# Poolings moved into the first projection, the compressing products split in two, silu and sigmoid from the exponential, and filling work redistributed

**Profile.** How to read it: one execution, slowest core, us unless ns; L and a number is a source line. 1 busy time by engine, 2 the same in 40 slices (tenths; PEclk the granted TensorE clock), 3 DMA queues, 4 the chain that set the end, 5 groups by cost and what they waited for, 6 DMA issues and landing times.

```text
span 1560.0 us, 21485 instructions
## 1 busy us (share of the span) xinstructions
PE 1530.2 (98%) x7704; PEld 1233.1 (79%) x7704; DVE 905.6 (58%) x1446; ACT 576.7 (37%) x885; POOL 211.4 (14%) x263
## 2 busy tenths in 40 slices
PE   9999999999999999999999999999999999999997
PEld 7876676788888888888788888777888888888885
DVE  6138666465666666333775753346566888887333
ACT  5234466444333333222326523236444233222221
POOL 2557212100000000000002462141100000000000
PEclk9999999999999999999999999999999999999998
DMA  6623112242322323222222351252432233223221
GB/s 209 224 75 101 62 42 89 109 146 86 106 94 94 105 85 126 93 93 78 94 95 102 112 149 41 96 209 82 147 123 95 94 96 101 99 94 120 93 93 72
DMA packets 58244, 164.72 MB, mean 106 GB/s; under 512 B 11952, under 2 KB 12344, under 8 KB 58048
## 3 DMA queue, kind: packets, MB, share of 16 engines
q1 hardware_dynamic: 52928, 158.07, 30.5%
q10 hardware_dynamic: 5248, 5.74, 1.2%
HBM read 148.83 MB, written 14.96 MB: 105 GB/s over the span
## 4 chain that ended last, share of the span: by engine, by line
PE 91%; DVE 3%; ACT 2%; DMA 2%; issue 1%; SPq 0%; POOL 0%; DVEq 0%; ACTq 0%
PE banks L1724 27%; PE banks L1725 26%; PE banks L1726 26%; PE banks L1823 2%; PE banks L1834 2%; PE banks L1865 2%; DMA X<-in_x 1%; ACT w_hi L803 1%; PE banks L2144 0%; PE banks L2108 0%; PE banks L2135 0%; PE banks L2124 0%; PE banks L2097 0%; PE banks L2064 0%; DMA w_raw<-in_w_mix 0%
## 5 line engine op out<-in xcount | busy, mean ns | idle before, releaser
L1724 PE MATMUL banks<-h_hi,w_hi 128*128 128x512 f32 x1312 | 525.9, 401 | 6.0 <-DVE stage L1188 2.0
L1726 PE MATMUL banks<-h_hi,w_lo 128*128 128x512 f32 x1312 | 512.1, 390 | 0.0
L1725 PE MATMUL banks<-h_lo,w_hi 128*128 128x512 f32 x1312 | 512.0, 390 | 0.0
L803 ACT ACTIVATE w_hi<-w_raw 128x1024 fp32r<-128x1024 f32 (+1 forms) x226 | 249.3, 1103 | 464.0 <-PE banks L1726 409.0
L1724 PEld LDWEIGHTS banks<-h_hi,w_hi 128*128 128x128 f32 x1312 | 246.6, 188 | 85.7 <-issue 23.6
L1726 PEld LDWEIGHTS banks<-h_hi,w_lo 128*128 128x128 f32 x1312 | 246.7, 188 | 52.3
L1725 PEld LDWEIGHTS banks<-h_lo,w_hi 128*128 128x128 f32 x1312 | 246.9, 188 | 51.0 <-issue 2.9
L562 DVE TENSOR_TENSOR w_lo<-w_raw,w_hi 128x1024 fp32r<-128x1024 f32 (+1 forms) x168 | 217.9, 1297 | 82.2 <-ACT w_hi L803 82.0
L570 POOL TENSOR_TENSOR w_lo<-w_raw,w_hi 128x256 fp32r<-128x256 f32 x232 | 182.4, 818 | 350.4 <-ACT w_hi L803 350.3
L1724 PE MATMUL banks<-act_hi,w_hi 128*128 128x512 f32 x352 | 136.9, 389 | 0.0
L1725 PE MATMUL banks<-act_lo,w_hi 128*128 128x512 f32 x352 | 136.9, 389 | 0.0
(11 more groups left out here) (299 smaller groups left out, 1742.0 us busy)
## 6 DMA issues: line engine op xcount, KB each, us to landing
w_raw<-in_w_up SPq DMA_DIRECT2D x88, 512.0 KB, 3.4
w_raw<-in_w_fill SPq DMA_DIRECT2D x44, 512.0 KB, 3.5
w_raw<-in_w_down SPq DMA_DIRECT2D x32, 704.0 KB, 4.0
late_scratch<-stage SPq DMA_DIRECT2D x44, 256.0 KB, 2.0
w_raw<-in_w_mix SPq DMA_DIRECT2D x16, 512.0 KB, 4.3
sg<-late_scratch SPq DMA_DIRECT2D x16, 512.0 KB, 3.8
w_raw<-in_w_out SPq DMA_DIRECT2D x16, 512.0 KB, 3.5
w_raw<-in_w_in SPq DMA_DIRECT2D x13, 512.0 KB, 3.5
```

The source lines that it names most:

```text
L803: act.activation(w_hi[:, c.slot, 0:kt * P], w_raw[:, c.slot, 0:kt * P], ACT.Copy)\
L1724: pe.matmul(dst, w_h, hi[:, kr, :], start=first and n == 0, stop=False)
L1725: pe.matmul(dst, w_h, lo[:, kr, :], start=False, stop=False)
L1726: mm = pe.matmul(dst, w_l, hi[:, kr, :], start=False, stop=last and n == len(ks) - 1)
```

**Starting point.**

| what | value |
|---|---|
| time, median of 3 runs | 1564.01 us (1562.08 to 1564.02) |
| profiled execution: its own time | 1561.8 us |
| profiled execution: span | 1560.0 us |
| TensorE (PE) busy | 1530.2 us, 98% |
| VectorE (DVE) busy | 905.6 us, 58% |
| ScalarE (ACT) busy | 576.7 us, 37% |
| GpSimd (POOL) busy | 211.4 us, 14% |
| chain that ended last | PE 91%, DVE 3%, ACT 2%, DMA 2%, issue 1% |
| granted TensorE clock, mean | 0.996 of full |

**Task.**

```python
proj = rms_norm(x, mix_norm_g) @ w_in
u, q, kv, nsa_g, merge_g = jnp.split(proj, split_at, axis=-1)
nsa_gates = sigmoid(nsa_g)                          # 24 columns
# pooling mixer: four groups of 128 columns, windows 2, 4, 8, 16
mean = (c - lag) / jnp.minimum(count, float(w))     # c: cumulative sum of u
outs.append((mean - uf[..., sl]) @ pool_w[gi])
# compressed keys and values: 31 blocks of 32 tokens, 16 apart
blk = kv[:, idx] + pe
hid = silu(einsum('bnlgd,ldh->bngh', blk, w1))
kc = einsum('bngh,hd->bngd', hid, w2)
# then three attentions (compressed, selected, window), each times its gate
# second block: gated delta rule in chunks of 64 (a triangular inverse, a scan over 8 chunks,
# a norm and a gate), a band attention, the merge; both blocks end in a convolved FFN
```

**Change tried.**

- The four poolings (running sums over windows of 2 to 16 tokens) go to VectorE, into the loop of the first projection, one behind each of the tiles 4, 6, 8 and 10. Two of them ran on GpSimd before, among the norms, and two on VectorE, among the small products of the compression.
- The 256 products of `compress()` are issued as 128 behind the first norm and 128 behind the second; the sum of their parts stands one norm later.
- Silu of the hidden layer and sigmoid of the gates are made from the exponential, with an add and a reciprocal on VectorE; ScalarE's Sigmoid and Silu and one table preload go.
- A sixth `compress` piece stands between the last two pool products, and the low parts of the pooled outputs are taken in two pairs on VectorE. The plan takes that piece from the attention's units.
- In the second block one more piece stands in front of the products that need the placed inverses (`placed`), taken from the attention's units too, and VectorE's eviction of a filling chunk (`serve("out", 1)`) goes ahead of the multiplication of the scan's output.

```diff
@@ -75,11 +75,11 @@
 FILL2, FILLED2 = fill_plan([("start", 1, 3, 1), ("norm", 8, 2, 1), ("gates", 2, 3, 1), ("rows", 4, 2, 1), ("keys", 4, 2, 1), ("inv", 3, 4, 1),
-                            ("placed", 1, 1, 1), ("level", 8, 1, 1), ("solve", 1, 1, 1),
+                            ("placed", 1, 2, 1), ("level", 8, 1, 1), ("solve", 1, 1, 1),
                             ("chunk", 8, 3, 2), ("out", 4, 3, 1), ("turn", 4, 2, 1),
-                            ("unit", 15, 17, 15)])
-FILL1, FILLED1 = fill_plan([("start", 1, 3, 1), ("norm", 6, 2, 1), ("turn", 3, 2, 1), ("compress", 5, 1, 1), ("scores", 2, 4, 1),
-                            ("unit", 27, 30, 27)])
+                            ("unit", 15, 16, 15)])
+FILL1, FILLED1 = fill_plan([("start", 1, 3, 1), ("norm", 6, 2, 1), ("turn", 3, 2, 1), ("compress", 6, 1, 1), ("scores", 2, 4, 1),
+                            ("unit", 27, 29, 27)])
 assert FILLED1 == PIECES * 2 * DK
 assert FILLED2 == PIECES * (12 + 2 * DK)
@@ -289,6 +289,7 @@
         cmp_red = area("cmp_red", [P, 3, 4 * NT * 2], F32, 95.5)
         cmp_s = area("cmp_s", [P, 2, NT, 4, NCMP], F32, 96)
         kc_tmp = area("kc_tmp", [P, 4, NCMP], F32, 100)
+        hid_e = area("hid_e", [P, 4 * NCMP], F32, 100)
         kc_two = area("kc_two", [P, 2, NCMP], F32, 100.75)
         cols1 = area("cols1", [P, 24], F32, 100.5)
         pc_t = area("pc_t", [P, NT * NH, P], F32, 30)
@@ -436,7 +437,7 @@
         l_low = sem("l_low")
         turned = [sem(f"turned{b}") for b in (1, 2)]
         v_copied = [sem(f"v_copied{b}") for b in (1, 2)]
-        gates_ready = sem("gates_ready")
+        sigmoid_step = sem("sigmoid_step")
         pad_zero, blk_zero = sem("pad_zero"), sem("blk_zero")
         pooled = sem("pooled")
         pool_mul = sem("pool_mul")
@@ -737,20 +738,15 @@
                 next_low(pool, "in1", i, j, 0, True)
             pool.wait_ge(copied["in1"], 15)
             pool.wait_ge(consts_in, 32)
-            pool.memset(pool_pad[:, :, 0:16], 0.0).then_inc(pad_zero, 1)
             pool.memset(kc_two[:, :, :], 0.0).then_inc(pad_zero, 1)
             pool.memset(vc_nat[:, :, :], 0.0).then_inc(pad_zero, 1)
             pool.wait_ge(pad_zero, 3)
             serve = lows("fill1", FILL1, FILLED1)
-            serve("norm", 2)
-            pooling(pool, 0)
-            serve("norm", 4)
-            pooling(pool, 1)
             serve("norm", 5)
             serve("turn", 2)
             pool.wait_ge(c_pe, 1)
             pool.memset(pc_t[:, :, :], 0.0).then_inc(blk_zero, 1)
-            serve("compress", 4)
+            serve("compress", 5)
             serve("scores", 0)
             serve("scores", 1)
             serve()
@@ -986,22 +982,23 @@
                 act.activation(hid_part.rearrange("p g c h -> p g (c h)"), banks[:, BO:BO + 2, 0:2 * P], ACT.Copy)\
                     .then_inc(c_act, 1)
+            def hidden_exponent():
+                act.wait_ge(c_pe, 2)
+                act.activation(hid_e[:, :], banks[:, BO + 1, 2 * P:2 * P + 4 * NCMP], ACT.Exp, scale=-1.0)\
+                    .then_inc(c_act, 1)
             act.wait_ge(copied["in1"], GT)
             serve = late("fill1", FILL1, FILLED1)
             inverse_roots([p1[:, t, :] for t in (4, 5, 6, 7, KS, KW)], None, nr_sq, None, nr_r, n_sq, n_ms, n_ln, n_inv,
-                          n_gain, 1.0 / DH, serve, {1: hidden_parts})
-            act.wait_ge(copied["in1"], 15)
-            act.activation(p1[0:24, GT, :], p1[0:24, GT, :], ACT.Sigmoid).then_inc(gates_ready, 1)
-            act.wait_ge(c_pe, 2)
-            act.activation(hid_t.rearrange("p c n -> p (c n)"), banks[:, BO + 1, 2 * P:2 * P + 4 * NCMP], ACT.Silu)\
-                .then_inc(c_act, 1)
+                          n_gain, 1.0 / DH, serve, {2: hidden_parts, 4: hidden_exponent})
             for v in range(2):
                 serve("turn", v)
                 act.wait_ge(turned[0], v + 1)
                 act.activation(v1_nat[:, v, :, :], bank(BO + v, NT), ACT.Copy).then_inc(v_copied[0], 1)
             act.wait_ge(turned[0], 3)
             act.activation(gate_t[:, :, :], banks[:, BT, 0:NT * 24].rearrange("p (a b) -> p a b", a=NT),
-                           ACT.Copy).then_inc(v_copied[0], 1)
+                           ACT.Exp, scale=-1.0).then_inc(v_copied[0], 1)
             serve("turn", 2)
             serve("compress", 0)
@@ -1013,7 +1010,6 @@
             act.activation(vc_nat[0:NCMP, :, :], banks[0:NCMP, BO + 1, 0:2 * DH].rearrange("p (a b) -> p a b", a=2),
                            ACT.Copy).then_inc(c_act, 1)
             serve("compress", 2)
-            logs_and_exps()
             act.wait_ge(c_pe, 5)
             act.activation(kc_tmp[:, 1, :], banks[:, BS, 0:NCMP], ACT.Ln, bias=EPS, scale=1.0 / DH)\
                 .then_inc(c_act, 1)
@@ -1025,7 +1021,9 @@
                 act.wait_ge(pool_mul, gi + 1)
                 act.activation(yp_hi[:, gi, :], bank(POOLED[gi % 2]), ACT.Copy, scale=param("pool_scale", gi, 1))\
                     .then_inc(yp_h, 1)
-            serve("compress", 4)
+                if gi == 1:
+                    serve("compress", 4)
+            serve("compress", 5)
             act.wait_ge(s_dve, 6)
             act.activation(cmp_s[:, :, :, :, :], cmp_s[:, :, :, :, :], ACT.Exp, scale=DH ** -0.5).then_inc(s_act, 1)
@@ -1374,13 +1372,18 @@
                 start(dve.tensor_scalar(rel_ext[:, 256:640], rel_row[:, 256:257].to_broadcast([NH, 384]), DH ** 0.5,
                                         None, ALU.mult))
+            dve.memset(pool_pad[:, :, 0:16], 0.0).then_inc(pad_zero, 1)
+            dve.wait_ge(pad_zero, 1)
             dve.wait_ge(inv_done, 1)
-            for i, j in units(dve, INFO["in1"][0], 2):
+            for i, j in units(dve, INFO["in1"][0], 6):
+                t = 2 * i + j
                 dve.wait_ge(chunk_done, chunk("in1", i, j).count(1))
-                at_ = BT if isinstance(i, int) and i == 0 else ACC
-                scaled(p1[:, lin(j, 2, i), :], bank(at_ + j)).then_inc(copied["in1"], 1)
-                if isinstance(i, int) and i == 1 and j == 0:
+                scaled(p1[:, t, :], bank((BT if i == 0 else ACC) + j)).then_inc(copied["in1"], 1)
+                if t == 2:
                     angles()
+                elif t in (4, 6, 8, 10):
+                    dve.wait_ge(copied["in1"], t // 2 - 1)
+                    pooling(dve, t // 2 - 2)
             dve.wait_ge(consts_in, 32)
@@ -1418,6 +1421,23 @@
                 dve.wait_ge(s_sq, 2 * n + 3)
                 sub(lo[:, n % 2, :], sq[:, n % 2, :], hi[:, n % 2, :]).then_inc(s_low, 1)
+            def gate_hidden():
+                dve.wait_ge(c_act, 2)
+                dve.tensor_scalar(hid_e[:, :], hid_e[:, :], 1.0, None, ALU.add).then_inc(sigmoid_step, 1)
+                dve.wait_ge(sigmoid_step, 1)
+                dve.reciprocal(hid_e[:, :], hid_e[:, :]).then_inc(sigmoid_step, 1)
+                dve.wait_ge(sigmoid_step, 2)
+                dve.tensor_tensor(hid_t.rearrange("p c n -> p (c n)"), banks[:, BO + 1, 2 * P:2 * P + 4 * NCMP],
+                                  hid_e[:, :], ALU.mult).then_inc(sigmoid_step, 1)
+            def gate_sigmoids():
+                dve.wait_ge(v_copied[0], 3)
+                dve.tensor_scalar(gate_t[:, :, :], gate_t[:, :, :], 1.0, None, ALU.add).then_inc(sigmoid_step, 1)
+                dve.wait_ge(sigmoid_step, 4)
+                dve.reciprocal(gate_t[:, :, :], gate_t[:, :, :]).then_inc(sigmoid_step, 1)
             serve = late("fill1", 0, FILL1, FILLED1, stage1)
             for n, (t, gain) in enumerate(tiles):
                 dve.wait_ge(n_inv, n + 1)
@@ -1426,16 +1446,14 @@
                 if n:
                     rotate(n - 1)
                 serve("norm", n)
+            gate_hidden()
             rotate(5)
             serve("turn", 0)
             for n in (1, 2):
                 serve("turn", n)
-            dve.wait_ge(pooled, sum(POOL_STEPS[:2]))
-            pooling(dve, 2)
-            serve("compress", 0)
-            pooling(dve, 3)
-            for n in (1, 2):
+            gate_sigmoids()
+            for n in (0, 1, 2):
                 serve("compress", n)
             dve.wait_ge(c_act, 6)
@@ -1443,6 +1461,14 @@
                                      ALU.mult, ALU.mult).then_inc(c_dve, 1)
             dve.wait_ge(c_dve, 1)
             dve.tensor_tensor(kc_tmp[:, 2, :], kc_t[:, :], rope[:, 0, 31:T:16], ALU.mult).then_inc(c_dve, 1)
+            def pooled_low(gi):
+                dve.wait_ge(yp_h, gi + 1)
+                dve.scalar_tensor_tensor(yp_lo[:, gi, :], bank(POOLED[gi % 2]), param("pool_scale", gi, 1),
+                                         yp_hi[:, gi, :], ALU.mult, ALU.subtract).then_inc(yp_l, 1)
+            for gi in range(2):
+                pooled_low(gi)
             serve("compress", 3)
             dve.wait_ge(c_pe, 6)
             dve.tensor_tensor(kc_tmp[:, 3, :], banks[:, BT, 0:NCMP], rope[:, 1, 31:T:16], ALU.mult)\
@@ -1453,11 +1479,10 @@
```

(44 more changed lines are left out.)

**Forecast.** TensorE, busy for 98% of the span, was taken to bound the kernel. Gains of 2.4 + 2.0 + 1.5 + 1.1 = 7.0 us, less half a microsecond returning as waits, gave 1557.5 us, range 1554.5 to 1562.0.

**After the run.** Change in run time: +0.23%.

| | before | changed |
|---|---|---|
| median | 1563.29 us (1560.55 to 1566.54, 20 runs) | 1566.43 us (1563.02 to 1569.49, 20 runs) |
| ratio to before | | 1.0023, 95% interval 1.0017 to 1.0028 |
| span of the profiled execution | 1560.0 us | 1563.9 us |

A forecast was written before the change was run, and what follows sets the result against it.

The forecast's parts named there:

- The step that failed: Both attentions: each loses a piece of filling, and half a microsecond of the 7.0 us gain was expected to return as waits.
- The pooled output: Between the second and third pool product: TensorE's 2.4 us wait for a pooled output's low part was expected back entirely.
- The stall inside the 256 small products: Inside the 256 small products: a 1.5 us stall with no engine behind it, which two bursts would probably avoid.
- The inverse products: Ahead of the inverse products: TensorE's 1.1 us wait would be covered by the new piece.
- The eviction in the second block: Second block: a filling chunk's eviction held TensorE 2.0 us; moved ahead of a multiplication VectorE waits to begin, all won.
- Silu and sigmoid: Hidden layer: silu's 1.3 us wait, a table load, counted as kept because VectorE's add, reciprocal and product stand there.
- The way to the other side: Projection: late evictions, or GpSimd's slower weight splits, stop TensorE four times by 3 us, giving about 1569 us; slower: 0.06.

**Why the prediction was wrong.**

The forecast was 1557.5 us, in a range of 1554.5 to 1562.0, with a chance of 0.06 for slower; 1566.43 was measured.

- **The main cause.** The change moves two pieces of filling work (six products each), one in each block, to fill two waits. That shifts the borders of the weight chunks by one piece against the fixed places where ScalarE, GpSimd and VectorE prepare the next chunk, and TensorE comes to three chunks before their lower parts: it waits 8.5 us for them against 1.4 before (0.7 of the difference stands in the projection and has another cause, below), and twice the granted clock fell to half with such a wait, some 1.7 us each. By the starts of the same products in the two profiled executions, the change lost 2.9 us in the first attention (225.5 us from a product ahead of it to one behind it, 222.5 before) and 3.0 in the second block (846.5 and 843.5), and had gained only 2.0 ahead of them: 3.9 in all, the difference of the spans. With the plans shifted back (each piece taken from a step shortly ahead of the tight places, so that the counts behind it are the old ones) and everything else of the change kept, the kernel took 1559.5 us instead of 1566.4; with the shift alone put into the kernel before, it took 1568.1 instead of 1563.2; with the shift kept and ScalarE's three conversions moved one step earlier, 1560.2 (1562.1 before in those runs), though in the second block part of the wait then went over to VectorE's eviction of the same chunks, which is also done at a fixed place.

- **The step that failed** is the one that let the attentions lose a piece each for half a microsecond of returning waits. In its place some 6 us net were lost, 2.9 in the first attention and 3.0 in the second block, there around the end of the scan and not in the attention. The step counted pieces as time to cover waits with (1.4 us each, two in all) and left the places of the other engines' work out of account. These do not move with the pieces: the conversions happen at program points. In the first attention the chunk that begins at piece 36 is converted in the step that begins at piece 34, and after the change 35, so TensorE had one piece left to do instead of two. ScalarE's conversion takes 1.0 us and GpSimd's first quarter of the lower part 0.7 us, and ScalarE comes to it only behind four exponentials.

- **The pooled output, 2.4 us: right.** With the poolings moved away and a piece in the gap, the wait for the low part of a pooled output was to go. It is gone in every run with that part of the change and stayed at 2.4 us in the kernel before with the plan alone shifted.

- **The stall inside the 256 small products, 1.5 us: right in outcome.** Two bursts of 128 were to avoid it. It stood at 1.4 us in the kernel before with the plan shifted and in no run with two bursts of 128. What stalls is not shown. The Trainium skill, "Runtime: NRT & Kernel Launch", section "Instruction fetch mechanics", says that the instruction store is refilled in 16 KiB blocks by the sequencer's own DMA queue and that crossing a border is mostly hidden; the instruction queue (q8) on the page of the profile agrees in size (0.70 MB in 43 packets, 16 KB each), but no run here ties the stall to a refill.

- **The inverse products, 1.1 us: right,** the new piece covers that wait; it is paid for by the shift.

- **The eviction in the second block, 2.0 us: right in outcome by luck, wrong in its reason.** The forecast credited the gain to VectorE's evicting ahead of its multiplication. In the changed kernel that edit does nothing: at 76 and at 79 pieces the same 19 chunks are whole, so there is nothing new to evict at that place, and VectorE's instructions come in the same order without it. The wait went because the chunk border had moved; it is gone as well in the kernel before with only the plan shifted. And where the edit does act, with the plan shifted back, TensorE waits 1.73 us there for the weights, against 1.97 before, because the chunk's lower part was late by nearly as much: in the kernel before, the wait that the profile puts down to the eviction hid a weight load that had idled 2.36 us for GpSimd. GpSimd's first quarter took 1.88 us there instead of 0.7, beside VectorE's multiplication, in every profile in which the two ran together. By the two waits, the edit alone is worth a quarter of a microsecond of the 2.0.

- **Silu and sigmoid, counted as no gain: the size was off by 0.8 us.** ScalarE's table load for silu, 1.28 us in the kernel before, is gone, but VectorE's three operations stand behind an eviction, in this timeline of the changed kernel (start us, us, engine, line, operation), and the reciprocal alone takes 0.93 us; the wait went from 1.3 to 2.1 us.

```profile
130.29 0.68 DVE L1186 TENSOR_TENSOR stage<-banks,rms_inv 128x512 f32<-128x512 f32 x1
130.89 0.21 DVE L1427 TENSOR_SCALAR hid_e<-hid_e 128x124 f32<-128x124 f32 x1
131.13 0.93 DVE L1429 RECIPROCAL hid_e<-hid_e 128x124 f32<-128x124 f32 x1
132.09 0.29 DVE L1431 TENSOR_TENSOR hid_t<-banks,hid_e 128x124 f32<-128x124 f32 x1
...
132.44 0.66 PE L1849 MATMUL banks<-consts,p 128*128 128x128 f32 x4 [2.11 <-DVE hid_t L1431]
```

- **The way to the other side** that the forecast named, poolings in the projection stopping TensorE four times by 3 us, came near the measured time (1569) by another road. The poolings cost 0.7 us of waits there, and 1.3 us by the starts of the products (the last 160 of the projection take 37.6 us instead of 36.3): no eviction held TensorE up, but GpSimd's splits did run slower beside them. In the stretch from 60 to 96 us, the kernel before and then the changed one (stretch and its length, then the busy time of PE, PEld, DVE, ACT and POOL with instructions, granted TensorE clock, DMA share, GB/s):

```profile
60.00:96.00 36.00, 36.00 (x160) 29.80 (x160) 7.46 (x11) 9.63 (x10) 19.08 (x27) 1.00 0.45 161
```

```profile
60.00:96.00 36.00, 35.32 (x155) 28.59 (x154) 17.55 (x25) 8.31 (x9) 21.38 (x26) 1.00 0.45 160
```

GpSimd takes 0.82 us for an instruction there instead of 0.71 (21.38 / 26 and 19.08 / 27), while VectorE is busy 17.6 us instead of 7.5. The wait of 3.0 us for the first lower parts of the activations at the start, 1.6 before, is not of the change: it went from 0.6 to 3.0 us among the seven profiled executions, with and without it.

- **What stays open.** With the plans shifted back, 1556 us were expected and 1559.5 measured. The expectation took off 7.1 us of waits and 3.4 of clock. By the starts of the same products 6.3 of these 10.5 us came back, 2.86 in the first attention and 3.47 in the second block. Of the rest, 0.7 us are the projection's; 1.7 us of wait stood at the eviction's place, behind GpSimd's quarter of 1.88 us, and 0.7 ahead of the inverse products, where ScalarE itself had waited for the chunk's transfer; and in the first attention 2.7 of wait and 1.7 of clock were counted where 2.9 had been lost; how TensorE made up for the rest no run shows. The trace also has a fall of the clock behind the wait for the hidden layer, but it is of the slowest of the ten executions (1561.8 us, mean granted clock 0.995, the others 0.996 to 0.998), so that fall need not stand in the median.

**What to carry to other kernels.**

Where filling work is doled out by count and other engines prepare it at fixed program points, moving one piece shifts every border behind it: ask for each border how many pieces lie between its preparation and its first use, and look at the tightest. A piece added to fill a wait is best taken from a step ahead of the next tight place, so that the counts behind it stay as they were. And a wait that names one engine may hide a second one that comes only a little earlier: look at the weight load beside the product before counting the whole wait as a gain.

**What the runs showed of the hardware.**

A wait of TensorE can cost about as much again behind it. The granted clock stood at 1.00 up to waits of 2.1 to 2.7 us and then, with some of them, fell to half, from 2.4 to 1.2 GHz (products of 0.63 us instead of 0.39), some 1.7 us of clock each time (a mean of 0.91 over 20 us). From a product ahead of the first attention to one behind it, the kernel before took 222.5 us; with the plan shifted, so with the wait of 2.7 us and no fall, 224.0; the changed kernel, with the wait and a fall, 225.5. In the profile with the plans shifted back it fell so behind the wait for the hidden layer, 2.10 us (start us, us, engine, line, operation):

```profile
132.67 1.04 PE L1849 MATMUL banks<-consts,p 128*128 128x128 f32 x4 [2.10 <-DVE hid_t L1431]
133.36 0.78 PE L1750 MATMUL banks<-h_hi,w_hi 128*128 128x512 f32 x1
133.93 0.63 PE L1751 MATMUL banks<-h_lo,w_hi 128*128 128x512 f32 x1
134.36 0.63 PE L1752 MATMUL banks<-h_hi,w_lo 128*128 128x512 f32 x1
```

It did not fall behind the same wait of 2.1 us in the changed kernel, nor behind the 2.7 us in the kernel before with the plan shifted, so such a fall is a risk of a wait and no fixed price. The Trainium skill, "TensorE: Matmul & The Clock Gate", section "What's actually happening", says that the clock passes either half or all of its pulses, by how busy the engine has been of late; the traces agree with the two levels (0.50 and 1.00 in stretches of 2 us that lie within one).

GpSimd can be slowed by VectorE. Its subtraction of 128x256 numbers took 0.7 us in the first attention and 1.88 us in all four profiles in which it began beside VectorE's multiplication of 128x2048 numbers (2.29 us); it ended 0.58 us behind the multiplication each time.
